# A block kernel's second FFN product: from which relu the first sweep's tiles wait

### Which function is being tuned?

```python
D_FF = 4 * D_MODEL
...
        u = jax.nn.relu(rmsnorm(x, ln2[l]) @ w_ff1[l])
        x = x + (u * u) @ w_ff2[l]
    return rmsnorm(x, ln_f)
```

### Which lines change?

In the first sweep of the second product, the wait ahead of tile `o` is no longer for the eighth relu of the group but for relu number `5 + o // 2`: tiles at `o` = 0, 1 wait for the fifth (unit 4), 2, 3 for the sixth, 4, 5 for the seventh, 6, 7 for the eighth (unit 7). The banks agree: `ffn_pair` of units 4, 5, 6, 7 is pair 2, 3, 0, 1, that is banks 4-5, 6-7, 0-1, 2-3, the order of `TILES`.

```diff
                 for kp in range(4):
                     pe.wait_ge(ff["lo"], i * 8 + (2 * kp + 3))
                     sweep_unit(n + (8 + kp), (n0 + kp) % 2, kp, U_hi, U_lo, 0,
-                               free=lambda o: pe.wait_ge(ff["relu"], i * 8 + 8))
+                               free=lambda o: pe.wait_ge(ff["relu"], i * 8 + (5 + o // 2)))
                 for kp in range(4):
                     sweep_unit(n + (12 + kp), (n0 + kp) % 2, kp, U_hi, U_lo, 0,
                                free=lambda o: pe.wait_ge(sw["ffn"], i * 16 + (8 + o + 1)))
```

### Where does the old version spend its time?

One profiled execution on the slowest core, in us unless ns is written; L12 is line 12 of the kernel. 1 busy time (PEld: TensorE's weight loads), 2 busy tenths in 40 slices (PEclk: granted clock), 3 DMA queues, 4 the chain that ended last, 5 costly groups with the idle time before them and its releaser, 6 DMA issues.

```text
span 2936.2 us, 35602 instructions
## 1 busy us (share of the span) xinstructions
PE 2813.8 (96%) x13860; PEld 2297.4 (78%) x13860; DVE 973.1 (33%) x1258; ACT 921.3 (31%) x1464; POOL 554.1 (19%) x230
## 2 busy tenths in 40 slices
PE   7999999999999999799999999999999999999998
PEld 6677788898888887577687777877687888888886
DVE  3544413645132231735433333231314212121222
ACT  4455531112221224334434443342423112021122
POOL 1000012221222222311110001341121222122221
PEclk9899999999999999799999999999999999999999
DMA  3000001111111122211110002230011111111112
GB/s 121 13 13 13 14 29 44 50 51 38 46 50 47 45 70 101 86 59 37 43 44 15 22 15 79 72 101 29 22 58 36 50 51 43 51 45 49 51 44 86
DMA packets 37751, 141.79 MB, mean 48 GB/s; under 512 B 4053, under 2 KB 4309, under 8 KB 37385
## 3 DMA queue, kind: packets, MB, share of 16 engines
q1 hardware_dynamic: 32688, 115.36, 11.9%
q10 hardware_dynamic: 4952, 24.82, 2.2%
HBM read 131.69 MB, written 8.47 MB: 48 GB/s over the span
## 4 chain that ended last, share of the span: by engine, by line
PE 69%; issue 24%; POOL 3%; DVE 2%; ACT 1%; ACTq 0%; DMA 0%; POOLq 0%; DVEq 0%
PE ps L422 40%; PE ps L499 17%; PE ps L599 3%; POOL w_lo L390 3%; PE ps L570 2%; PE ps L588 1%; PE ps L942 1%; PE ps L477 1%; PE ps L967 1%; PE ps L445 0%; PE ps L641 0%; PE ps L983 0%; DVE lnf_xn L2160 0%; ACT ln_sq L1072 0%; PE ps L585 0%
## 5 line engine op out<-in xcount | busy, mean ns | idle before, releaser
L390 POOL TENSOR_TENSOR w_lo<-w_raw,w_hi 128x1024 fp32r<-128x1024 f32 x219 | 537.5, 2455 | 2336.3 <-ACT w_hi L1028 2336.3
L422 PE MATMUL ps<-A_hi,w_hi 128*128 128x512 f32 (+2 forms) x2048 | 587.8, 373 | 6.4 <-DVE mla_tmp L1749 1.5
L422 PE MATMUL ps<-A_hi,w_lo 128*128 128x512 f32 (+2 forms) x2048 | 583.2, 371 | 3.6 <-issue 3.6
L422 PE MATMUL ps<-A_lo,w_hi 128*128 128x512 f32 (+2 forms) x2048 | 583.6, 371 | 0.0
L1028 ACT ACTIVATE w_hi<-w_raw 128x1024 fp32r<-128x1024 f32 x219 | 230.9, 1055 | 682.0 <-PE ps L499 525.5
L422 PEld LDWEIGHTS ps<-A_hi,w_hi 128*128 128x128 f32 x2048 | 364.6, 188 | 75.1 <-issue 7.1
L422 PEld LDWEIGHTS ps<-A_hi,w_lo 128*128 128x128 f32 x2048 | 366.5, 188 | 70.4 <-issue 4.0
L422 PEld LDWEIGHTS ps<-A_lo,w_hi 128*128 128x128 f32 x2048 | 366.8, 188 | 66.5
L2065 DVE TENSOR_TENSOR X<-ps,X 128x512 f32<-128x512 f32 x96 | 66.3, 691 | 426.5 <-PE ps L499 426.5
L499 PE MATMUL ps<-w_hi,A_hi 128*128 128x512 f32 x512 | 200.8, 392 | 5.3 <-issue 3.7
L499 PE MATMUL ps<-w_hi,U_hi 128*128 128x512 f32 x512 | 199.6, 390 | 4.5 <-ACT relu L1580 4.5
(11 more groups left out here) (368 smaller groups left out, 3372.1 us busy)
## 6 DMA issues: line engine op xcount, KB each, us to landing
w_raw<-in_units SPq DMA_DIRECT2D x203, 512.0 KB, 3.3
X<-in_x ACTq DMA_DIRECT2D x4, 1024.0 KB, 11.4
X<-in_x ACTq DMA_DIRECT2D x1, 4096.0 KB, 15.1
x_spill<-X ACTq DMA_DIRECT2D x1, 4096.0 KB, 12.2
X<-x_spill ACTq DMA_DIRECT2D x1, 4096.0 KB, 12.2
out<-lnf_xn SPq DMA_DIRECT2D x8, 512.0 KB, 2.6
w_raw<-in_units SPq DMA_DIRECT2D x12, 256.0 KB, 2.7
negm_bc<-negm_rows ACTq DMA_DIRECT2D x4, 512.0 KB, 3.8
```

The source lines that it names most:

```text
L390: nc.gpsimd.tensor_tensor(w_lo[:, slot, :], w_raw[:, slot, :], w_hi[:, slot, :].bitcast(F32), ALU.subtract).then_inc(w_lo_ready, 1)
L422: last = nc.tensor.matmul(out, w[:, slot, o:o + m], v[:, k, cols] if k is not None else v[:, cols], start=(first and j == 0 and q == 0), s ...
```

### How fast was the old version?

| what | value |
|---|---|
| median of 3 runs | 2938.25 us (2933.88 to 2938.81) |
| the profiled execution's own time | 2938.02 us |
| its span | 2936.2 us |
| mean granted TensorE clock | 0.985 of full |
| TensorE matmul busy | 2813.8 us (96%) |
| VectorE, ScalarE, GpSimd busy | 973.1, 921.3, 554.1 us (33%, 31%, 19%) |

### Faster or slower?

About level: a run takes 0.22% less time than it did.

| | before | after |
|---|---|---|
| median of 22 runs each | 2939.45 us (2933.88 to 2947.39) | 2933.43 us (2929.69 to 2941.02) |
| ratio, 95% interval | | 0.9978 (0.997 to 0.9986) |
| span of the profiled execution | 2936.2 us | 2935.8 us |
| its own time | 2938.02 us | 2937.66 us |
| its mean granted clock | 0.985 | 0.982 |

The change makes the kernel faster by 0.22%, with an interval of 0.14 to 0.3%. The medians differ by 6.0 us; their quotient is 0.9980, a little nearer to 1 than the ratio of 0.9978, and well inside its interval.

What follows compares the result with a forecast made beforehand. The prediction took TensorE to bound the kernel where the change acts. Removing 1.28 us a group, 5.1 us for four, from 2938.25 gave 2933.2 us, a gain of 0.17%, expected between 2930.5 and 2936.5.

Steps and rivals of the forecast that it cites:

- TensorE bounds this stretch, so the wait goes to the end one for one: Behind the FFN's seams TensorE keeps setting the pace to the end, so the whole 5.1 us gain reaches the end.
- Start to start, 1.28 us a group, 5.1 for four: Last group's seam: the sweep's first matmul started at 2836.42, back to back near 2835.14; 1.28 us won per group, 5.1 for four.
- No tile waits any more, and the next weights are in time: First sweep: eighth relu needed after about 8.2 us, done within about 1.1; next unit's low part needed only 10.9 us in.
- Comparing with four values in place of one might stall TensorE: Loop waits: working out four values, or moved instruction fetches, might stall TensorE 1 us at eight places, giving near 2941 us.
- The chances: For the whole kernel's time: faster by over 0.2% 0.27, within 0.2% 0.70, slower by over 0.2% 0.03.

### Why was the prediction right?

The prediction was 2933.2 us against 2938.25, a gain of 5.1 us or 0.17%. Measured were 2933.43 against 2939.45, 6.0 us, ratio 0.9978 (0.997 to 0.9986). That the time came within 0.3 us is partly luck: the prediction started from a median of 3 runs, 1.2 us below that of the 22, and its gain was 0.9 us too small, and the two nearly cancel. The mechanism below does not rest on that.

**Main cause.** Before, the second product's first sweep stood still at its start in each of the four FFN groups, until ScalarE had done the last relu of the first product (1.02 us), though the sweep's first tile writes banks that had been read three relus earlier. The wait ahead of the first tile is the whole matter: with that one wait moved alone the kernel took 2932.16 us against 2939.19 (ratio 0.9977), and with all waits moved but that one it took 2938.69 (ratio 0.9996, interval 0.9987 to 1.0006).

**TensorE bounds this stretch, so the wait goes to the end one for one.** Right. After the change the waits for the relu, 4.5 us in four, are gone, nothing took their place, and from the first relu to the last norm tile the kernel needed 692.3 us instead of 698.0. With the wait made 2.4 us longer a group instead, nothing was taken up later: the kernel took 18.2 us more, 9.7 of them the longer waits and the rest matmuls at the lower clock behind them.

**Start to start, 1.28 us a group, 5.1 for four.** This is the gap from the start at which the sweep's first matmul would have followed the first product to the start that it had, and the last group's was that. As the price of a stop it was slightly too small. In the trace before, the matmul behind the wait is followed by the next after 0.33 us and not 0.23, and the first eight steps lost 0.13 us that the first start does not show. The first group's gap was also longer, 1.37 us. A stop cost about 1.4 us, and four made 5.7.

**No tile waits any more, and the next weights are in time.** Right: in the last group the sweep's first matmul starts two steps of 0.23 us after the last pair of the first product, 0.20 us before the relu begins. Even with the second tile still waiting for the last relu, TensorE lost only 0.03 us there, since the first tile's six matmuls take 1.36 us, and the relu, which starts 0.20 us behind the first of them, 1.03.

**Comparing with four values in place of one might stall TensorE.** This way to the other side did not come: the kernel with the same four values, but its first tile waiting as before, took the same time as before.

**The chances.** The most likely case was named as within 0.2%, with 0.27 for faster by over 0.2%. The measured ratio of 0.9978 lies just beyond that line, and its interval spans it. The missing 0.15 us or so a group is what separates 0.17% from the 0.19% that 5.7 us of 2938 are; whether the true gain is above or below 0.2% stays open.

### What carries over to other kernels?

Where an in-order engine is the limit, look at each change of phase for a wait that names the last of a row of producers while the first consumer needs an early one. Only the first consumer's wait has to be right: its own work covers the last producer if it lasts until that one is done, here 1.36 us against 0.20 + 1.03. Size such a gap from start to start, and take in the first few steps behind it, which can be slower than the pace.

### What did the runs show of the hardware that was not expected?

**An idle stretch can cost more than its length.** In the kernel whose sweep waited 2.4 us longer a group, for the high part that is split off behind the last relu, the four waits of 3.5 to 3.6 us of an otherwise full TensorE were each followed by matmuls at the lower clock, with 1.7 to 3.0 us lost. In the first two groups the clock was low from the restart on; in the last two it fell 1.3 and 0.6 us after it. The stops of 1.1 to 1.2 us before the change had no such tail: in the trace before, the granted clock was 1.00 from 2240 to 2900 us, over all four. The Trainium skill, TensorE: Matmul & The Clock Gate, in its section Wait — 56ns, not 53.3ns?, gives back-to-back starts of 426.7 ns at 512 columns on the cold array and 215.7 ns on the warm one. The first agrees with the 0.43 us here; the second is below the 0.227 us at which this kernel's fp32 matmuls start at a granted clock of 1.00, and for this kernel the measurement decides.

**The same stop does not always have the same tail.** The FFN's last three groups are a loop, and at each of its two turns TensorE stops for 1.4 to 2.0 us, with nothing in the profile that it waits for. Of the ten such stops in the five traces one had a slow tail. At the first turn the clock stayed at 1.00 in the trace before (2.03 us) and in that of the change (1.80 us). In the kernel with only the first tile's wait moved (2.04 us) it fell about 1.4 us after the restart, as its timeline and windows show:

```profile
2574.95 0.63 PE L422 MATMUL ps<-A_hi,w_lo 128*128 128x512 f32 x2 [2.04 <-issue]
2575.41 0.62 PE L422 MATMUL ps<-A_hi,w_hi 128*128 128x512 f32 x2
...
2576.33 1.02 PE L422 MATMUL ps<-A_hi,w_lo 128*128 128x512 f32 x2
2577.14 1.06 PE L422 MATMUL ps<-A_hi,w_hi 128*128 128x512 f32 x2
...
2579.70 0.67 PE L422 MATMUL ps<-A_hi,w_hi 128*128 128x512 f32 x2
```

```profile
2574.00:2577.00 3.00, 2.05 (x8) 1.70 (x8) 0.00 (x0) 0.00 (x0) 1.61 (x1) 0.89 0.14 25
2577.00:2580.00 3.00, 3.00 (x9) 2.31 (x9) 0.00 (x0) 0.00 (x0) 0.00 (x0) 0.54 0.43 156
```

From 2576.33 to 2579.70 us, eight matmuls took 3.37 us where 8 x 0.227 = 1.8 would do. That is most of the reason why this profiled execution needed 2934.4 - 2240.1 = 694.3 us from the first relu to the last norm tile, 2.0 more than the changed kernel, though its median is as good. The spread of 11 to 15 us within the runs of one kernel goes with the mean granted clock: of the 22 runs of the changed kernel the three at 0.981 took 2940.1 to 2941.0 us, and the three at 0.985 took 2929.7 to 2930.9. That dips like this one make the spread, and the 5.2 us by which the two profiled executions came apart ahead of the FFN, fits this but was not tested. The spread is why a change of 6 us needs many runs, and a reading by stage.
